# A hybrid decoder layer on eight cores: chunks split 41 and 23, float32 weights kept at first or second use, and row, key and retention work put at other places of a group

## The chip, the cores and the metric

One Trainium2 chip, 8 cores in two dies (cores 0 to 3 and 4 to 7). One program runs on all cores; a register that holds the core's role chooses one of two instruction streams. The metric is the device time of the slowest core in microseconds. Nothing is exchanged between cores.

## The reference, cut to what matters

```python
D_MODEL = 2048; BATCH = 4; SEQ = 8192; RET_HEADS = 8; CHUNK = 128; D_FF = 5632
def swiglu(x, w_gate, w_up, w_down):
    return (jax.nn.silu(x @ w_gate) * (x @ w_up)) @ w_down
...
    h = swiglu(rmsnorm(x, ffn1_pre_g[l]), ffn1_w_gate[l], ffn1_w_up[l], ffn1_w_down[l])
    x = x + 0.5 * rmsnorm(h, ffn1_post_g[l])
    h = rmsnorm(x, mix_pre_g[l])
    z = h @ w_in[l]
    q, k, v, g, u, vs = jnp.split(z, split_at, axis=-1)
    ...
    ret = retention_chunkwise(rotary(q), rotary(k), v)     # a state runs over the chunks of 128
    ret = layernorm_nobias(ret, ret_norm_g) * jax.nn.silu(g)
    sgu = spatial_gating(jax.nn.gelu(u), jax.nn.gelu(vs), sgu_norm_g[l], sgu_w_s[l], sgu_b_s[l])
    x = x + rmsnorm(jnp.concatenate([ret, sgu], -1) @ w_out[l], mix_post_g[l])
    h = swiglu(rmsnorm(x, ffn2_pre_g[l]), ffn2_w_gate[l], ffn2_w_up[l], ffn2_w_down[l])
    x = x + 0.5 * rmsnorm(h, ffn2_post_g[l])
```

Everything but the retention works on each row alone or within a chunk of 128 rows. The retention state of a head goes from chunk to chunk, so a core that takes over in the middle of a sequence needs the state up to there.

## The kernel before, in words

A sequence of 8192 rows is 64 chunks of 128 rows; two cores share a sequence. The even core (role 0, called A here) computes the first 40 chunks whole. The odd core (role 1, B) first goes over the same 40 chunks for the state alone (feed-forward 1, then keys and values and the state: the prefix), and then computes the last 24 chunks whole (the main part). Chunks go in groups of four, one list entry each: `ROLE_A = [4] * 10`, `ROLE_B = [4] * 6`. So A has 10 main groups, B has 10 prefix groups and 6 main groups.

In a group (`program`), feed-forward 1 (`ffn(0, ...)`) makes 44 hidden blocks of 128 (`unit`: gate and up, 32 matmuls with 128x128 weights stationary and the group's rows, 512 columns, moving), then the down projection (`part`: a chunk's 128 rows stationary, 512 weight columns moving, 4 column blocks `cb`). The mixing (`mix`) starts with the gating values (`tm_first`, `sgu_ln`), then for i = 0 to 3 two heads at a time: keys (`k_block`), values (`v_block`), the keys turned back to rows (`k_flush`), queries, gates (`g_block`), with the retention of the two heads before in four steps between them (`ret_ab`, `ret_c`, `ret_d`); then gating (`sgu_mm`, `u_block`) and the output projection. Then feed-forward 2. Each core's weights are float32 in memory. A bf16 tile of 1.049 MB is one entry of the list `wq`; a main group has 168 entries and a prefix group 76, or 164 and 74 whole tiles, since the last entry of each column block of the down projection is half a tile. They are streamed through six slots `WS` in order; a slot is asked for again as soon as TensorE has read it (`w_free`, `w_pump`, `w_issue`). A tile's first use reads its 2.097 MB of float32 with a casting transfer on POOL's queue and stores the bf16 tile to a scratch array from SP's queue; every later use loads the scratch copy from SP's queue.

Between the parts stands a boundary of three steps for each chunk tt: `S1` (the residual sum), `S2` (square sum, root, and the normalised rows `XNTOK`, on ScalarE), `S3` (16 transposes on TensorE, and two VectorE multiplications that write `XNT`). `XNTOK` has two buffers. `class Boundary` (and `mid.s1`, `mid.s2`, `mid.s3`) says when each is put into the stream. Each engine runs its stream in order, so what decides is the order in which the Python code emits steps: no planner is used. After a mixing, the first four hidden blocks of feed-forward 2 are done by halves of the group, chunks 0 and 1 first (`halves`), so that they can start before the rows of chunks 2 and 3 are ready. The rows of the next group are made inside feed-forward 2 (`dhooks`: a load to `XST` and `S2` ahead of a column block, `S3` behind it). At the start, all constants share one semaphore (`const`), and each of the four first chunks goes through `S2`, `S3` in turn; the gating weights (`sgu_weights`) are loaded one by one when block 8 of the first group begins.

## Time and profile before

| what | value |
|---|---|
| time, median of 3 runs | 12964.89 us (12958.31 to 12965.4) |
| the profiled execution's own time | 13041.89 us |
| span of its slowest core (core 1, B) | 13040.2 us |
| spans of the other B cores (3, 5, 7) | 12960.8, 12946.9, 12951.7 us |
| spans of the A cores (0, 2, 4, 6) | 12470.5, 12476.9, 12461.9, 12465.2 us |
| busy share on core 1: TensorE, VectorE, ScalarE, GpSimd | 96%, 21%, 16%, 1% |
| moved by DMA on core 1 | 2138.27 MB, mean 164 GB/s |

Read it so: the time is the span of the slowest core, so the four B cores set it, and A has some 490 us to spare. TensorE is busy nearly all the time on all cores. Core 1 is 79 us behind core 3, which runs the same stream.

### The profile page before, as it was taken

To read this page: it belongs to the slowest core of one execution; us is meant where nothing else is said; L and a number is where in the kernel's file an instruction comes from. 1 tells how busy PE (TensorE), PEld (TensorE's weight loads), DVE (VectorE), ACT (ScalarE), POOL (GpSimd) and SP (SyncE) were. 2 spreads that over 40 slices of the span, in tenths; PEclk is the share of its full clock that TensorE was granted. 3 is DMA by queue.
4 is the path that set the end of the run, shared out by engine and by line. 5 is a ranking of instruction groups with operands and counts; after the bars stand their busy time and mean duration, and the time that the engine had idled before them with its cause. 6 is when DMAs were issued, how large, how long until landed. Compare 5 with 4: busy or idle time off the path is not lost.

```text
span 13040.2 us, 160363 instructions; the slowest of 8 cores (12461.9 to 13040.2 us)
## 1 busy us (share of the span) xinstructions
PE 12489.0 (96%) x64712; PEld 6242.9 (48%) x64712; DVE 2730.9 (21%) x4475; ACT 2084.8 (16%) x3457; POOL 174.5 (1%) x280
## 2 busy tenths in 40 slices
PE   6889999999999999999989999999999999999999
PEld 3344444444444444445534554455446445544554
DVE  1021220221202212122201321141114012311321
ACT  1021120210202202111211221021112111210210
POOL 0000000000000000000000000000000000000000
PEclk9999999999999999999999999999999999999988
DMA  9965444444444444446995435434543454344333
GB/s 208 218 186 164 149 159 150 158 164 148 161 149 163 160 151 160 161 153 176 237 275 191 142 139 188 153 133 149 190 150 130 158 182 150 131 165 174 136 126 122
DMA packets 324623, 2138.27 MB, mean 164 GB/s; under 512 B 34736, under 2 KB 36016, under 8 KB 91440
## 3 DMA queue, kind: packets, MB, share of 16 engines
q1 hardware_dynamic: 254592, 1807.86, 39.6%
q0 software_dynamic: 60224, 285.23, 10.2%
q10 hardware_dynamic: 9072, 34.82, 0.9%
q8 instruction: 530, 8.68, 0.3%
q14 instruction: 205, 1.68, 0.0%
HBM read 2102.60 MB, written 197.13 MB: 176 GB/s over the span
## 4 chain that ended last, share of the span: by engine, by line
PE 86%; DMA 7%; DVE 4%; issue 2%; ACT 1%; DVEq 0%; ACTq 0%; POOLq 0%; POOL 0%; SPq 0%
PE PS L295 85%; DMA WS<-wu 3%; DMA WS<-wd 2%; PE PS L430 1%; DMA sd<-WS 1%; DVE XNT L433 0%; ACT XNTOK L417 0%; DVE Xs L447 0%; DVE REG L643 0%; DVE REG L645 0%; DVE REG L641 0%; DMA REG<-sgu_w 0%; DVE REG L433 0%; DMA XST<-x 0%; DVE RST L713 0%
## 5 line engine op out<-in xcount | busy, mean ns | idle before, releaser
L295 PE MATMUL PS<-XNT,WS 128*128 128x512 bf16 (+1 forms) x22016 | 4770.8, 380 | 164.6 <-DVE XNT L433 92.5
L295 PE MATMUL PS<-WS,REG 128*128 128x512 bf16 (+1 forms) x18560 | 3752.4, 365 | 71.8 <-DMA WS<-wd 69.8
L295 PEld LDWEIGHTS PS<-XNT,WS 128*128 128x128 bf16 x22016 | 2191.6, 100 | 2689.9 <-issue 441.1
L295 PE MATMUL PS<-REG,WS 128*128 128x512 bf16 x14080 | 3063.5, 381 | 19.2 <-DVE REG L433 13.5
L295 PEld LDWEIGHTS PS<-WS,REG 128*128 128x128 bf16 x18560 | 1828.3, 99 | 1977.7 <-issue 195.8
L295 PEld LDWEIGHTS PS<-REG,WS 128*128 128x128 bf16 x14080 | 1381.2, 98 | 1696.0 <-issue 51.9
L508 DVE TENSOR_TENSOR REG<-PS,REG 128x512 bf16<-128x512 f32 (+1 forms) x992 | 672.1, 679 | 5926.1 <-PE PS L295 5909.9
L506 ACT ACTIVATE REG<-PS 128x512 f32<-128x512 f32 (+1 forms) x992 | 579.9, 586 | 5882.4 <-PE PS L295 5871.6
L479 DVE TENSOR_TENSOR REG<-PS,GS 128x512 f32<-128x512 f32 x448 | 308.5, 690 | 2904.4 <-PE PS L295 2902.1
L482 ACT ACTIVATE REG<-PS 128x512 f32<-128x512 f32 x448 | 266.6, 596 | 3108.7 <-PE PS L295 1939.2
L295 PE MATMUL PS<-WS,XNT 128*128 128x256 bf16 x5632 | 630.6, 273 | 15.0 <-DMA WS<-win 11.7
L295 PEld LDWEIGHTS PS<-WS,XNT 128*128 128x128 bf16 x5632 | 549.2, 98 | 81.5 <-issue 16.5
L417 ACT ACTIVATE XNTOK<-Xs,ST 128x2048 bf16<-128x2048 f32 x132 | 264.3, 2002 | 229.8 <-DVE ST L416 229.8
L430 PE MATMUL PS<-IDB,XNTOK 128*128 128x128 bf16 x2432 | 172.7, 228 | 116.5 <-ACT XNTOK L417 74.5
L412 ACT ACTIVATE XNTOK<-Xs 128x2048 bf16<-128x2048 f32 x132 | 250.4, 1897 | 16.4 <-DMA Xs<-x 16.4
L430 PEld LDWEIGHTS PS<-IDB,XNTOK 128*128 128x128 bf16 x2432 | 155.8, 102 | 136.9 <-issue 127.6
L447 DVE SCALAR_TENSOR_TENSOR Xs<-REG,ST,Xs 128x2048 f32<-128x2048 f32 x88 | 206.9, 2351 | 9.5
L641 DVE TENSOR_TENSOR REG<-PS,COS 128x512 f32<-128x512 f32 x176 | 121.3, 689 | 407.0 <-PE PS L295 406.1
L433 DVE TENSOR_TENSOR XNT<-PS,GP_mpre 128x1024 bf16<-128x1024 bf16 x128 | 156.2, 1220 | 95.8 <-PE PS L430 86.0
L647 DVE TENSOR_TENSOR REG<-REG 128x512 bf16<-128x512 f32 x176 | 121.8, 692 | 18.7 <-DVE REG L645 0.5
L645 DVE TENSOR_TENSOR REG<-PS,SSG 64x512 f32<-64x512 f32 x176 | 120.5, 685 | 18.6 <-DVE REG L643 0.5
L643 DVE TENSOR_TENSOR REG<-PS,SSG 64x512 f32<-64x512 f32 x176 | 122.0, 693 | 2.4
(97 smaller groups left out, 2285.6 us busy)
## 6 DMA issues: line engine op xcount, KB each, us to landing
WS<-sg SPq DMA_DIRECT2D x440, 1024.0 KB, 5.0
WS<-su SPq DMA_DIRECT2D x440, 1024.0 KB, 5.4
WS<-sd SPq DMA_DIRECT2D x400, 1024.0 KB, 5.0
WS<-sin_ SPq DMA_DIRECT2D x200, 1024.0 KB, 5.9
Xs<-x POOLq DMA_DIRECT2D x64, 1024.0 KB, 11.1
WS<-wg POOLq DMA_DIRECT2D x44, 1024.0 KB, 32.0
WS<-wu POOLq DMA_DIRECT2D x44, 1024.0 KB, 35.6
sg<-WS SPq DMA_DIRECT2D x44, 1024.0 KB, 10.9
```

What stands on the lines that cost most here:

```text
L295: A("pe", lambda e, o=out, l=lhsT, r=rhs, st=start, sp=stop: e.matmul(o, lhsT=l, rhs=r, start=st, stop=sp), reads=reads, writes=[("ps", ps)])
L412: A("act", lambda e: e.activation(out=xb[:], in_=src, func=AF.Square, accum_out=ST[:, tt:tt + 1]), reads=names, writes=[xn, ("s2", tt)])
L417: A("act", lambda e: e.activation(out=xb[:], in_=src, func=AF.Copy, scale=ST[:, 8 + tt:9 + tt]), reads=names + [("r2", tt)], writes=[xn])
L430: A("pe", lambda e, pb=pb, k8=k8, kc=kc: e.transpose(out=pb[:, k8 * 128:(k8 + 1) * 128], in_=xb[:, kc * 128:(kc + 1) * 128], identity=IDB[:]),
L433: A("dve", lambda e, pb=pb, half=half: e.tensor_tensor(out=xt[:, half * 8:(half + 1) * 8, tt * 128:(tt + 1) * 128], in0=pb.rearrange("p (a ...
L447: A("dve", lambda e: e.scalar_tensor_tensor(out=dst, in0=H[:, tt, :], scalar=ST[:, 52 + tt:53 + tt], in1=Xs[:, tt, :], op0=ALU.mult, op1=A ...
L479: A("dve", lambda e: e.tensor_tensor(out=H[:, tt, cb * 512:(cb + 1) * 512], in0=PS[bk][:], in1=GS[:, cb * 512:(cb + 1) * 512], op=ALU.mult ...
L482: A("act", lambda e: e.activation(out=SILU[tt % 2][:], in_=PS[bk][:], func=AF.Square, accum_out=ST[:, 16 + tt * 4 + cb:17 + tt * 4 + cb]), ...
L506: A("act", lambda e: e.activation(out=SILU[si][:, 0:n], in_=PS[pg][:, 0:n], func=AF.Silu), reads=[("ps", pg)], writes=kSILU[si])
L508: A("dve", lambda e: e.tensor_tensor(out=ACTT[:, j, a:z], in0=PS[pu][:, 0:n], in1=SILU[si][:, 0:n], op=ALU.mult), reads=[("ps", pu)] + kSI ...
L643: A("dve", lambda e: e.tensor_tensor(out=RB[i][0:64, 0:w], in0=PS[b][64:128, 0:w], in1=SSG[0:64, 0:w], op=ALU.mult), reads=[("ps", b), "SS ...
L647: A("dve", lambda e: e.tensor_tensor(out=dstT[:, h, 0:w], in0=RA[i][:, 0:w], in1=RB[i][:, 0:w], op=ALU.add), reads=kRA[i] + kRB[i], writes ...
```

## The change

The chunks are split 41 and 23, in groups of four and three (A: eight of four, three of three; B: the prefix in the same eleven groups, then five of four and one of three). A weight tile's first use still casts from float32, but only every third new tile is stored then; the others are read from float32 a second time at their second use and stored then, and loaded from scratch from the third use on. At the start, the constants that the first rows need get a semaphore of their own, the gating weights come in one transfer, the first rows go two chunks ahead, and the first feed-forward begins by halves. In `mix`, `k_flush` stands behind the queries, `ret_d` behind the next keys (or the next `u_block`, or `sgu_mm`). At the boundary to feed-forward 2 the steps stand one output block earlier, three weight pairs instead of two are done by halves, and the last chunk's `S3` for the next group stands inside the last column block. In the prefix, `S2` stands one block earlier.

```diff
-ROLE_A = [4] * 10
-ROLE_B = [4] * 6
+ROLE_A = [4] * 8 + [3] * 3
+ROLE_B = [4] * 5 + [3]
...
-        touched = set()
+        uses = {}
+        stored = set()
+        firsts = [0]
...
-            if key in touched:
+            if key in stored:
                 dma("sp", dst, src, "ws%d" % slot, reads=[("scr", key)], writes=[("ws", slot)])
             else:
-                touched.add(key)
+                again = key in uses
+                uses[key] = True
+                firsts[0] += 0 if again else 1
                 wf = wtile(WF, key)
                 A("pool", lambda e, o=dst, i=wf: e.dma_start(out=o, in_=i, max_dma_last_dim=8192),
                   writes=[("ws", slot)], dma_sem="wc%d" % slot)
-                dma("sp", src, dst, "sv%d" % slot, reads=[("ws", slot)], writes=[("scr", key)])
+                if again or firsts[0] % 3 == 0:
+                    stored.add(key)
+                    dma("sp", src, dst, "sv%d" % slot, reads=[("ws", slot)], writes=[("scr", key)])
...
-                for b in range(2):
+                for b in range(3):
                     sl.append((w_get(("g", f, b)), w_get(("u", f, b))))
                 for hi, (c0, c1, before) in enumerate(halves):
-                    for j in range(4):
+                    for j in range(6):
...
                     for tt in range(nt):
+                        if ("mid", tt) in dhooks:
+                            dhooks[("mid", tt)]()
...
                 k_block(i, nt)
+                if i > 1:
+                    ret_d(2 * i - 4, nt)
+                    ret_d(2 * i - 3, nt)
                 if i > 0:
                     ret_ab(2 * i - 2, nt)
                     ret_ab(2 * i - 1, nt)
                 v_block(i, nt)
+                proj_fm(i, nt, lambda b, cc, i=i: rotary(b, 2 * i + cc, nt, QT, kQT(2 * i + cc)))
                 k_flush(i, nt)
-                proj_fm(i, nt, lambda b, cc, i=i: rotary(b, 2 * i + cc, nt, QT, kQT(2 * i + cc)))
...
                 g_block(i, nt)
-                if i > 0:
-                    ret_d(2 * i - 2, nt)
-                    ret_d(2 * i - 1, nt)
...
+            after = {}
             for tt in range(nt):
...
+                k = 2 * tt + 1
+                after.setdefault(k, []).append(lambda tt=tt: mid.s1(tt))
+                after.setdefault(min(k + 1, 2 * nt - 1), []).append(lambda tt=tt: mid.s2(tt))
+            for k in range(2 * nt):
+                tt, cb = k // 2, 2 + k % 2
+                if k == 2 * nt - 2:
+                    mid.s3(0)
...
+                h_evac(b, tt, cb)
+                if k == 2 * nt - 2 and nt > 2:
+                    mid.s3(1)
+                for fn in after.get(k, []):
+                    fn()
...
+        S2(0)
+        if n0 > 1:
+            S2(1)
+        S3(0, "f1pre")
+        if n0 > 2:
+            S2(2)
+        if n0 > 1:
+            S3(1, "f1pre")
+        if n0 > 3:
+            S2(3)
...
-                halves = [(0, 2, {0: lambda m=mid2: m.s3(1), 2: lambda m=mid2: m.s3(2)}),
-                          (2, nt, {0: lambda m=mid2, nt=nt: m.s3(nt - 1)})]
+                halves = [(0, 2, {2: lambda m=mid2: m.s3(2), 5: lambda m=mid2, nt=nt: m.s3(nt - 1)}), (2, nt, {})]
...
                 if nn == 4:
-                    dh[("post", 3)] = lambda: S3(3, "f1pre")
+                    dh[("mid", nt - 2)] = lambda: S3(3, "f1pre")
```

The order of TensorE's instructions in the mixing of a main group of four, before. `PS<-XNT,WS` of 32 is one projection block (keys, queries or gates), `PS<-WS,XNT` of 64 the values, `PS<-IDB,REG` the `k_flush` of two heads, `PS<-REG` a step of the retention, `PS<-IDF,REG` the `ret_d` of two heads:

```order
L295 MATMUL PS<-XNT,WS 128x512 x32
L295 MATMUL PS<-WS,XNT 128x256 x64
L658 MATMUL PS<-IDB,REG 128x128 x8
L295 MATMUL PS<-XNT,WS 128x512 x96
L295 MATMUL PS<-REG 128x128 x16
L295 MATMUL PS<-WS,XNT 128x256 x64
L658 MATMUL PS<-IDB,REG 128x128 x8
L295 MATMUL PS<-XNT,WS 128x512 x32
L295 MATMUL PS<-REG 128x128 x16
L295 MATMUL PS<-XNT,WS 128x512 x32
L733 MATMUL PS<-IDF,REG 128x128 x8
```

The same place of the changed kernel:

```order
L296 MATMUL PS<-XNT,WS 128x512 x32
L296 MATMUL PS<-WS,XNT 128x256 x64
L296 MATMUL PS<-XNT,WS 128x512 x32
L673 MATMUL PS<-IDB,REG 128x128 x8
L296 MATMUL PS<-XNT,WS 128x512 x64
L296 MATMUL PS<-REG 128x128 x16
L296 MATMUL PS<-WS,XNT 128x256 x64
L296 MATMUL PS<-XNT,WS 128x512 x32
L673 MATMUL PS<-IDB,REG 128x128 x8
L296 MATMUL PS<-REG 128x128 x16
L296 MATMUL PS<-XNT,WS 128x512 x64
L748 MATMUL PS<-IDF,REG 128x128 x8
```

A projection block of 32 now stands between the values and `k_flush`, and two of them (gates, next keys) instead of one between `ret_c` and `ret_d`.

TensorE at the boundary from the output projection (`PS<-WS,REG` with 256 columns) to feed-forward 2 (`PS<-XNT,WS`), before. `PS<-IDB,XNTOK` of 16 is the `S3` of one chunk:

```order
L295 MATMUL PS<-WS,REG 128x256 x480
L430 MATMUL PS<-IDB,XNTOK 128x128 x16
L295 MATMUL PS<-WS,REG 128x256 x32
L430 MATMUL PS<-IDB,XNTOK 128x128 x16
L295 MATMUL PS<-XNT,WS 128x256 x64
L430 MATMUL PS<-IDB,XNTOK 128x128 x16
L295 MATMUL PS<-XNT,WS 128x256 x64
L430 MATMUL PS<-IDB,XNTOK 128x128 x16
L295 MATMUL PS<-XNT,WS 128x256 x128
L295 MATMUL PS<-XNT,WS 128x512 x1280
```

And in the changed kernel:

```order
L296 MATMUL PS<-WS,REG 128x256 x448
L443 MATMUL PS<-IDB,XNTOK 128x128 x16
L296 MATMUL PS<-WS,REG 128x256 x32
L443 MATMUL PS<-IDB,XNTOK 128x128 x16
L296 MATMUL PS<-WS,REG 128x256 x32
L296 MATMUL PS<-XNT,WS 128x256 x64
L443 MATMUL PS<-IDB,XNTOK 128x128 x16
L296 MATMUL PS<-XNT,WS 128x256 x96
L443 MATMUL PS<-IDB,XNTOK 128x128 x16
L296 MATMUL PS<-XNT,WS 128x256 x224
L296 MATMUL PS<-XNT,WS 128x512 x1216
```

The transposes of chunks 0 and 1 moved ahead of the last output blocks, those of chunks 2 and 3 behind two and five blocks of feed-forward 2, and the part with 256 columns grew from 256 to 384 matmuls.

SP's queue when B's second prefix group begins, before: only loads, `WS<-sg` and `WS<-su`, from scratch.

```order
L292 DMA sin_<-WS 128x4096 x8
L292 DMA WS<-sg 128x4096
L292 DMA WS<-su 128x4096
L292 DMA WS<-sg 128x4096
L292 DMA WS<-su 128x4096
```

And in the changed kernel, where `sg<-WS` and `su<-WS` are stores that wait for a cast on POOL's queue:

```order
L293 DMA sin_<-WS 128x4096 x3
L293 DMA sg<-WS 128x4096
L293 DMA su<-WS 128x4096
L293 DMA WS<-sg 128x4096
L293 DMA su<-WS 128x4096
L293 DMA sg<-WS 128x4096
L293 DMA WS<-su 128x4096
```

In the second group each load from scratch now stands behind two stores of that queue; three of the first group's eight `win` tiles are stored in place of all eight.

## Rows read from the trace of the kernel before

**Rows 1.** All cores: span and mean granted TensorE clock.

```profile
core 3: 12960.8 us, clock 0.975
```

**Rows 2.** Stretches of core 1, busy us of each engine, clock, DMA: its last group.

```profile
11738.00:13025.00 1287.00, 1259.07 (x6239) 627.23 (x6238) 258.01 (x433) 188.59 (x337) 1.88 (x4) 0.91 0.40 139
```

**Rows 3.** Stretches of core 3 (B), cut at groups; columns as in rows 2.

```profile
64.00:800.00 736.00, 638.09 (x2665) 281.51 (x2666) 104.44 (x154) 85.17 (x132) 50.78 (x74) 0.81 0.96 215
...
800.00:1334.00 534.00, 525.99 (x2688) 256.33 (x2686) 110.16 (x177) 84.58 (x132) 2.11 (x4) 0.99 0.52 156
1334.00:5592.00 4258.00, 4201.77 (x21504) 2048.88 (x21504) 880.38 (x1417) 677.00 (x1057) 16.93 (x32) 0.99 0.45 157
5592.00:6887.00 1295.00, 1199.01 (x6337) 610.35 (x6338) 278.75 (x482) 205.53 (x356) 69.99 (x103) 0.97 0.78 213
8101.00:9316.00 1215.00, 1179.21 (x6304) 607.03 (x6303) 271.14 (x449) 206.30 (x356) 5.59 (x11) 0.98 0.45 155
...
11743.00:12961.00 1218.00, 1174.55 (x6240) 602.72 (x6238) 261.14 (x437) 189.56 (x340) 2.56 (x5) 0.98 0.43 149
```

**Rows 4.** The same of core 0 (A): first group, and the groups from the third on.

```profile
70.00:1545.00 1475.00, 1239.59 (x6214) 619.03 (x6314) 272.96 (x457) 205.53 (x356) 118.77 (x174) 0.92 0.99 239
...
2757.00:12458.00 9701.00, 9380.55 (x49575) 4849.15 (x50366) 2155.68 (x3576) 1632.59 (x2829) 46.51 (x88) 0.98 0.45 155
```

**Rows 5.** TensorE's timeline in the mixing, core 3: start, us, instruction, idle before.

```profile
8644.10 7.07 PE L295 MATMUL PS<-XNT,WS 128*128 128x512 bf16 x32
...
8663.44 1.21 PE L733 MATMUL PS<-IDF,REG 128*128 128x128 f32 x4 [3.37 <-DVE REG L724]
```

**Rows 6.** The same at the boundary to feed-forward 2.

```profile
8841.02 9.49 PE L295 MATMUL PS<-XNT,WS 128*128 128x256 bf16 x64 [6.84 <-DVE XNT L433]
8850.35 1.06 PE L430 MATMUL PS<-IDB,XNTOK 128*128 128x128 bf16 x16
8851.24 7.15 PE L295 MATMUL PS<-XNT,WS 128*128 128x256 bf16 x64
```

**Rows 7.** TensorE's waits in one main group, core 3, 8101 to 9316: total, times, longest.

```profile
PE PS L295 <- DVE XNT L433: 15.9, 3, 6.8
PE PS L733 <- DVE REG L724: 11.6, 4, 3.4
PE PS L658 <- DVE REG L647: 7.2, 2, 4.6
```

**Rows 8.** TensorE's waits in eight prefix groups, core 3, 1334 to 5592.

```profile
PE PS L430 <- ACT XNTOK L417: 39.7, 16, 4.6
```

**Rows 9.** TensorE's timeline at the end of feed-forward 2, core 3.

```profile
9316.02 1.44 PE L295 MATMUL PS<-XNT,WS 128*128 128x512 bf16 x3 [6.72 <-DVE XNT L433]
```

**Rows 10.** The page, costliest groups: line, instruction, count, busy us, mean ns of one.

```profile
L417 ACT ACTIVATE XNTOK<-Xs,ST 128x2048 bf16<-128x2048 f32 x132 | 264.3, 2002 | 229.8 <-DVE ST L416 229.8
...
L412 ACT ACTIVATE XNTOK<-Xs 128x2048 bf16<-128x2048 f32 x132 | 250.4, 1897 | 16.4 <-DMA Xs<-x 16.4
...
L447 DVE SCALAR_TENSOR_TENSOR Xs<-REG,ST,Xs 128x2048 f32<-128x2048 f32 x88 | 206.9, 2351 | 9.5
L641 DVE TENSOR_TENSOR REG<-PS,COS 128x512 f32<-128x512 f32 x176 | 121.3, 689 | 407.0 <-PE PS L295 406.1
L433 DVE TENSOR_TENSOR XNT<-PS,GP_mpre 128x1024 bf16<-128x1024 bf16 x128 | 156.2, 1220 | 95.8 <-PE PS L430 86.0
```

**Rows 11.** DMA of core 3, 200 to 600: queue, packets, MB written, share of 16 engines.

```profile
q0 software_dynamic: 11483, 44.22, 75.3%
q1 hardware_dynamic: 6054, 43.04, 26.9%
```

**Rows 12.** The same of core 0, 1000 to 1500.

```profile
q0 software_dynamic: 17443, 68.62, 70.6%
```

**Rows 13.** Timeline of the start, core 3.

```profile
25.52 0.37 SPq L292 DMA_DIRECT2D sg<-WS  x1
...
42.30 1.87 PE L430 MATMUL PS<-IDB,XNTOK 128*128 128x128 bf16 x16 [42.30 <-DMA BST<-sgu_b]
```

More of the change, by code:

```diff
@@ L361, in program, with cload, close_lot @@
         cl = []
-        def cload(out, in_, name, eng="act"):
-            dma(eng, out, in_, "const", writes=[name])
-            cl.append((name, sc.ops[-1].id))
+        def cload(out, in_, name, sem):
+            dma("act", out, in_, sem, writes=name if isinstance(name, list) else [name])
+            cl.append((name, sem, sc.ops[-1].id))
+        def close_lot(sem):
+            last = max(i for _, q, i in cl if q == sem)
+            for nm, q, _ in cl:
+                if q == sem:
+                    for k in (nm if isinstance(nm, list) else [nm]):
+                        sc.lw[k] = last
         def load_x(ch, tt, dst=None, names=None):
@@ L376, in program @@
         w_pump()
-        cload(IDB[:], C_IDB[:], "IDB")
+        cload(IDB[:], C_IDB[:], "IDB", "const")
         for k_ in ("f1pre", "mpre", "f2pre"):
-            cload(GPRE[k_][:], GTP[k_][:], "GPRE" + k_)
-        cload(INVF[:], C_INVF[:], "INVF")
-        cload(TAB[:], C_TAB[:], "TAB")
-        cload(IDF[:], C_IDF[:], "IDF")
-        cload(MASK[:], C_MASK[:], "MASK")
-        cload(RETG[:], G_RET[:], "RETG")
-        cload(SGUG[:], G_SGU[:], "SGUG")
-        cload(BST[:].rearrange("p a b -> p (a b)"), SGU_B.partition_broadcast(128), "BST")
-        for nm, _ in cl:
-            sc.lw[nm] = cl[-1][1]
+            cload(GPRE[k_][:], GTP[k_][:], "GPRE" + k_, "const")
+        close_lot("const")
+        cload(INVF[:], C_INVF[:], "INVF", "const2")
+        cload(TAB[:], C_TAB[:], "TAB", "const2")
+        cload(IDF[:], C_IDF[:], "IDF", "const2")
+        cload(MASK[:], C_MASK[:], "MASK", "const2")
+        cload(RETG[:], G_RET[:], "RETG", "const2")
+        cload(SGUG[:], G_SGU[:], "SGUG", "const2")
+        cload(WSG, SGU_W.rearrange("g p c -> p g c"), kWSG, "const2")
+        cload(BST[:].rearrange("p a b -> p (a b)"), SGU_B.partition_broadcast(128), "BST", "const2")
+        close_lot("const2")
         A("dve", lambda e: e.memset(EPST[:], EPS), writes=["EPST"])
@@ L522, in ffn @@
                             w_free(2)
-                b0 = 2
+                b0 = 3
             for b in range(b0, 22):
@@ L829, in mix @@
             u_block(0, nt)
+            ret_d(4, nt)
+            ret_d(5, nt)
             ret_ab(6, nt)
@@ L839, in mix @@
             u_block(2, nt)
+            sgu_mm(6, nt)
+            sgu_mm(7, nt)
             ret_d(6, nt)
             ret_d(7, nt)
-            sgu_mm(6, nt)
-            sgu_mm(7, nt)
             u_block(3, nt)
@@ L860, in mix @@
             sl = [w_get(("out", 4 + q)) for q in range(4)]
+            after = {}
             for tt in range(nt):
[L862 to L878 removed]
+                k = 2 * tt + 1
[5 more added lines that the diff above has]
+                    mid.s3(0)
+                b = ps_next()
+                for q in range(2):
+                    out_mm(sl[(cb - 2) * 2 + q], tt, b, q * 256)
+                    if tt == nt - 1:
+                        w_free(1)
+                h_evac(b, tt, cb)
[13 more added lines that the diff above has]
+            S2(3)
         use_b = False
@@ L899, in program @@
             else:
-                ffn(0, "f1post", nt, XNT, lambda c: [("XNT", c)], None, hooks, {}, mid)
+                begin = None
+                if gi == 0 and nt > 2:
+                    begin = [(0, 2, {1: lambda: S3(2, "f1pre"), 2: lambda nt=nt: [S3(t, "f1pre") for t in range(3, nt)]}), (2, nt, {})]
+                ffn(0, "f1post", nt, XNT, lambda c: [("XNT", c)], begin, hooks, {}, mid)
             if kind == "p":
@@ L908, in program @@
                     load_x(nch + tt, tt)
+                done = 0
                 for i in range(4):
+                    if i == 0:
+                        S2(0)
+                        if nn > 1:
+                            S2(1)
+                    elif i + 1 < nn:
+                        S2(i + 1)
                     k_block(i, nt)
-                    if i < nn:
-                        S2(i)
                     if i > 0:
                         k_flush(i - 1, nt)
-                    if 0 < i <= nn:
-                        S3(i - 1, "f1pre", (XNTB, kXNTB))
-                for t in range(3, nn):
-                    S3(t, "f1pre", (XNTB, kXNTB))
+                    if i < nn:
+                        S3(i, "f1pre", (XNTB, kXNTB))
                 k_flush(3, nt)
@@ L951, in fin, with post3 @@
                 dma("pool", Y[o:o + 128, :], H[:, tt, :], "st%d" % tt, reads=kH(tt))
-            old = dh.get(("post", 3))
-            def post3(nt=nt, old=old, nxt=nxt):
-                if old is not None:
-                    old()
+            def post3(nxt=nxt):
                 if nxt is not None:
```

23 lines of the change are left out of this document (3 added, 20 removed).

## The prediction, made before the changed kernel ran

> **What bounds the kernel now.** First the table of cores: the four B cores set the time. Core 1 is slowest, but only through its last group, 1287 us at a granted clock of 0.91 [rows 2], where core 3 takes 1214 a group at 0.98. So I count on core 3: 12960.8 us [rows 1] and 1.7 outside the span (13041.89 - 13040.2), 12962.5; the median of the runs is 12964.9. Busy shares next: TensorE 96%, no other engine over 21%. So the time is TensorE's own work and its waits, and the stretches by group [rows 3] show where they lie. Eight prefix groups take 4258 us, 532.3 each; the first takes 736 (it starts at 64), with DMA at 0.96. Main groups take 1214, their first 1295, with DMA at 0.78. A's first group takes 1475 with DMA at 0.99, its last eight 9701, 1213 each [rows 4].
>
> Pace: 32 matmuls of 512 columns take 7.07 us [rows 5], 64 of 256 columns 7.15, 16 of 128 columns 1.06 [rows 6]. Less the last one's tail these are 216, 109 and 56 ns a step, a straight line in the columns. Put on the counts of a group it gives 1165 us for a main group and 522.6 for a prefix group. What is left, 49 and 10 us, is waits and the clock after them. In a main group TensorE waits 15.9 us for `XNT`, 11.6 for the retention's rows and 7.2 for rotated keys [rows 7], and after each long wait it works at 1.2 GHz for a while (64 matmuls took 9.49 us behind a wait, 7.15 otherwise [rows 6], so 2.3 more). In prefix groups it waits 39.7 us over eight for `XNTOK` [rows 8].
>
> **The split.** No row has 384 columns; a matmul of them could cost from 109 ns (256 columns) to 216 (512). The line gives 163, and with three points on it I take that. A prefix group has 1536 matmuls of 512 columns (331.8 us); the rest, 190.8, goes with the chunks. With three chunks: 1536 x 0.163 + 0.75 x 190.8 = 393, with 9 of waits 402. A main group of three: 3136 x 0.163 + 0.75 x (1165 - 677) = 876, 874 as the last.
>
> **Mixing.** `k_flush` moves behind a query block: 7.07 us of matmuls cover the 7.2 of waits and the transposes between them, and 0.4 stays. `ret_d` waits up to 3.4 us behind one block [rows 5]; a second block of 6.9 covers it with 3 over. Heads 6 and 7 only get 0.4 us (two `sgu_mm`) more ahead; of their wait (at least 11.6 - 3 x 3.4) I leave 1.6. VectorE, where `ret_d`'s multiplication now stands behind the keys' rotation, is busy 271 of 1215 us [rows 3].
>
> **Boundary to feed-forward 2.** Today's 15.9 us are 6.84 ahead of its first block [rows 6], 6.72 ahead of the next group [rows 9] and 2.3 ahead of the second halves. I walked VectorE and ScalarE through the new order with today's durations (residual sum 2.35, square 1.9, copy 2.0, an `S3` twice 1.22 [rows 10]). At an output block every 3.5 us, the residual sum of chunk 2 ends only as the last output block starts, and VectorE has the multiplications of chunks 0 and 1 behind it in its line. So the first block still waits, some 5.7 us. The second halves begin 21 us after the first instead of 14 and wait no more. The next group's last `S3` goes ahead of two chunks' matmuls, 12 us: its 6.7 goes to nothing; if that cover fails it is 6.7 again.
>
> A main group then has 5.7 + 1.6 + 0.4, one loss of 2.3 to the clock and 4 for what I don't see: 1165 + 14 = 1179. Bounds: 1168 (no wait at the boundary) and 1190 (one more wait with its clock). In a group of three the steps of two chunks no longer fit under the output blocks: I take 20 of waits, 894 as B's last. In prefix groups VectorE's 32 us for the keys (eight rotations of four times 0.69, four `S3` [rows 10]) meet 31 us of TensorE, so most of the wait stays: 531.
>
> **Weights.** The first group is bound by DMA: 44.22 MB cast and 43.04 MB stored in 400 us [rows 11]. A cast costs 0.753 x 400 / 42.2 = 7.1 us of the 16 engines and a store 0.269 x 400 / 41.0 = 2.6, where TensorE needs 6.93 a tile (32 matmuls). Later, when the odd cores no longer cast, core 0's cast costs 0.706 x 500 / 65.4 = 5.4 [rows 12]. New: three tiles are three casts and one store, and in the second group two casts, two stores and a load. Both are 2.447 MB of memory traffic a tile (2.097 read, a third of 1.049 stored), where it was 3.146. Two groups are 148 tiles. Bounds: below, all hidden behind TensorE; above, (3 x 7.1 + 2.6) / 3 = 8.0 us a tile. I take the traffic of the bound stretch, (2 x 44.22 + 43.04) MB in 400 us, 329 GB/s, since all eight cores cast then, as in rows 11's stretch: 2.447 / 0.329 = 7.4 us a tile. 148 x 7.4 = 1100, with 30 for rows and constants (10 MB) and 25 in which all slots are full: the second group ends at 1155, not at 1334. Below: the first weight is there at 25 (SP's store waits for it), the transposes no longer wait until 42 for `sgu_b` [rows 13], six tiles are done at 84, then 481 + 10 + 532: 1107. Above: 148 x 8.0 + 55 = 1240.
>
> The HBM Reference of the Trainium skill (Specifications) gives 716 GB/s for the two cores of a domain, 358 each. By it a tile would take 2.447 / 0.358 = 6.8 us, less than TensorE's 6.93, and the sum would be 48 us lower; the trace shows 329 while all cores cast.
>
> SP's queue now has loads behind stores that wait for casts. A slot is asked for four tiles (27.7 us) ahead; only where the casts take longer is the load late, and that is in the price above.
>
> In the main part the first group's 90 new tiles come while A only loads: 3 x 5.4 + 2.6 = 18.8 us for three tiles against 20.8 of TensorE. Hidden, but where four tiles are held at once some come late; 14 us: 1193. In the group behind it 8: 1187.
>
> **The sum, core 3.** To the second group's end 1334 -> 1155: -179. Prefix 4258 -> 6 x 531 + 3 x 402 = 4392: +134. First main group 1295 -> 1193: -102. The rest 4 x 1214 + 1218 = 6074 -> 1187 + 2 x 1179 + 1176 + 894 + 16 of tail = 5631: -443. 12962.5 - 590 = 12372. For A: first group until 1300 (it casts beside B till 1155), second 1195, six of 1179, three of 898, 16: 12279, 90 less.
>
> **Rivals.**
> - *The clock falls (slower).* With fewer gaps on all cores, the granted clock could stay where core 1's last group had it: 0.91, 6.0% longer than 1214 [rows 2, 3]. On the whole, 12372 x 1.06 = 13110. It decides from 5% on, a mean of about 0.93. For it: 0.81 in core 3's first group. Against it: 0.97 to 0.99 in all its others, with eight cores dense [rows 3]. TensorE: Matmul & The Clock Gate of the Trainium skill (Part 1, Seeing it yourself) tells of a limiter that holds 13/16 of the clock once three cores of a die run dense matmuls; by that rule all groups would have been there, and this trace has it only in parts of those two.
> - *The second use costs as the first did.* Two groups at today's 9.5 us a tile (400 / 42.2): 148 x 9.5 + 55 = 1461, 306 more: 12680. For it: the second group's casts bring their stores along, as now. Against it: a third less traffic.
> - *The waits stay.* VectorE and ScalarE work in order, and the moved steps may wait there behind others: 35 us in five groups, 12550. For it: the boundary is tight by my own walk.
> - *384 columns cost as 512.* 53 ns x (3 x 1536 + 3136) = 410: 12780. Against it: the line.
>
> **The numbers.** The forecast 0.72; waits stay 0.13; second use 0.06; clock 0.04; columns 0.03; else (A as the bound) 0.02. Range: 1107 to 1240 for the start, 1168 to 1190 in four groups, 20 us for the groups of three, added up -112 and +149, and the near part of the waits rival: 12260 to 12540. A measurement tells a change of 0.2% (26 us) from none. Faster 0.95, same 0.01, slower 0.04.
>
> **What would show it.** The second prefix group's end near 1155, DMA near 1.0 until then; prefix groups of three at 402; no TensorE wait over 2 us for the retention's rows or the rotated keys; one wait near 6 us ahead of feed-forward 2 and none ahead of the next group; the first main group under 1200; A's span some 90 us below B's. I am wrong if the first two groups end after 1250, if groups of three take over 440 or 930, or if a new line stands among TensorE's waits in the main groups.

## The result, and the profile after

The changed kernel takes 12565.8 us (median of four runs, 12562.0 to 12569.8) where the kernel before takes 12964.9 beside it: the ratio of the means is 0.9694, 95% interval 0.9675 to 0.9713. It is faster, but 194 us short of the forecast 12372, and 26 us outside the range. Some timed runs were disturbed, in several experiments most of them, so every time here and below is the median of the undisturbed runs, and of e6, e7 and e10 that of the one least disturbed run.

The table of cores shows the same order as before: B cores set the time, and core 3 is still a fair one to read [rows 1].

```profile
core 0: 12358.2 us, clock 0.990
...
core 3: 12543.3 us, clock 0.987
...
core 7: 12568.1 us, clock 0.987
```

Stretches of core 3 in the changed kernel, cut at its groups (busy us of TensorE, its weight loads, VectorE, ScalarE, GpSimd, then the granted clock, the DMA share and GB/s): the two first prefix groups, six of four, three of three; three lines of main groups; the last group of three. They answer to [rows 3].

```profile
43.00:648.00 605.00, 538.71 (x2889) 276.41 (x2890) 108.92 (x164) 90.08 (x142) 53.57 (x78) 0.96 0.97 192
648.00:1230.00 582.00, 532.43 (x2690) 257.96 (x2689) 109.94 (x177) 85.31 (x132) 34.60 (x51) 0.97 0.92 226
1230.00:4434.00 3204.00, 3150.65 (x16108) 1532.15 (x16106) 656.40 (x1059) 504.49 (x787) 12.16 (x23) 0.99 0.47 156
4434.00:5699.00 1265.00, 1201.77 (x7229) 697.20 (x7230) 262.15 (x479) 206.32 (x344) 5.27 (x10) 0.98 0.56 196
5699.00:6891.00 1192.00, 1171.41 (x6394) 612.56 (x6393) 273.52 (x472) 206.26 (x355) 67.95 (x99) 0.99 0.71 176
6891.00:8086.00 1195.00, 1170.41 (x6368) 610.99 (x6366) 270.56 (x451) 207.16 (x358) 49.21 (x73) 0.99 0.73 211
8086.00:9263.00 1177.00, 1165.64 (x6370) 609.43 (x6369) 270.52 (x451) 206.48 (x358) 6.33 (x12) 1.00 0.45 161
11614.00:12543.00 929.00, 881.61 (x5609) 536.39 (x5607) 208.65 (x398) 155.66 (x306) 3.83 (x8) 0.98 0.54 196
```

Set against the forecast's sum, term by term (core 3, us):

| stretch | forecast | measured | miss |
|---|---|---|---|
| end of the second prefix group | 1155 | 1230 | +75 |
| six prefix groups of four | 3186 | 3204 | +18 |
| three prefix groups of three | 1206 | 1265 | +59 |
| first and second main group | 2380 | 2387 | +7 |
| three main groups of four (8086 to 11614) | 3534 | 3528 | -6 |
| last group of three, with the tail | 910 | 929 | +19 |

That is 172 of the 194; the rest is that cores 5 and 7 end up to 25 us behind core 3, and 12 and 18 us of that are there at the end of the second group. So the main groups of four came out as forecast, and the miss sits in the first two groups and the groups of three, with a little in the other prefix groups.

TensorE's waits in the first two groups, 40 to 1230 (what it waited for: us in total, times, longest). The transfer-bound waits for `wd` and `wu` are in the tile price of the forecast; the two largest are not, the next group's rows (`XNTOK`) and one load from scratch (`sin_`):

```profile
PE PS L443 <- ACT XNTOK L430: 40.8, 4, 30.2
PE PS L296 <- DMA WS<-sin_: 16.1, 1, 16.1
PE PS L296 <- DMA WS<-wd: 14.5, 12, 5.0
PE PS L296 <- DMA WS<-wu: 10.7, 12, 1.4
```

The same view of the six prefix groups of four and of the three of three. Before, `XNTOK` was the wait of a prefix group [rows 8]; now in groups of four it is `L673`, `k_flush` waiting for rotated keys, and in groups of three it is both:

```profile
PE PS L673 <- DVE REG L662: 33.8, 11, 4.5
...
PE PS L443 <- ACT XNTOK L430: 3.7, 6, 1.0
...
PE PS L443 <- ACT XNTOK L430: 35.1, 9, 7.4
PE PS L673 <- DVE REG L662: 26.6, 16, 4.6
```

And of one main group, 8086 to 9263. [Rows 7] had 15.9, 11.6 and 7.2 here; the retention's rows (`L748`) are down to 1.4 and the rotated keys (`L673`) to 0.3:

```profile
PE PS L443 <- ACT XNTOK L430: 4.6, 2, 4.1
PE PS L296 <- DVE XNT L446: 2.6, 1, 2.6
PE PS L296 <- ACT REG L519: 1.9, 1, 1.9
PE PS L748 <- DVE REG L739: 1.4, 1, 1.4
PE PS L673 <- DVE REG L662: 0.3, 1, 0.3
```

TensorE's timeline at that group's boundary and at its end (start, us, instruction, idle before): 2.58 where 6.84 stood [rows 6], and the next group begins with no wait [rows 9].

```profile
8799.18 7.15 PE L296 MATMUL PS<-XNT,WS 128*128 128x256 bf16 x64 [2.58 <-DVE XNT L446]
...
9262.92 7.29 PE L296 MATMUL PS<-XNT,WS 128*128 128x512 bf16 x33
```

### The profile page after: what moved, and what is told of

Its sections match the earlier page's. It is cut to its first block, busy times and chain, and to the rows that moved or that the text cites. A ratio compares the mean times of both kernels' runs of the same rounds, so it can differ in the third digit from the quotient of the medians.

```text
span 12568.1 us, 164663 instructions; the slowest of 8 cores (12355.6 to 12568.1 us)
## 1 busy us (share of the span) xinstructions
PE 12151.1 (97%) x66400; PEld 6355.2 (51%) x66400; DVE 2705.9 (22%) x4559; ACT 2085.4 (17%) x3507; POOL 252.2 (2%) x390
## 4 chain that ended last, share of the span: by engine, by line
PE 87%; DMA 6%; DVE 3%; issue 2%; ACT 2%; ACTq 0%; DVEq 0%; SPq 0%; POOLq 0%; POOL 0%; another core or an unknown queue 0%
PE PS L296 86%; DMA WS<-wu 1%; DMA WS<-wd 1%; DMA WS<-su 1%; PE PS L443 1%; DMA WS<-wg 1%; DMA WS<-sin_ 1%; DMA WS<-win 0%; ACT XNTOK L425 0%; DVE REG L658 0%; DMA Xs<-x 0%; DVE REG L660 0%; ACT XNTOK L430 0%; DVE REG L656 0%; DVE REG L446 0%
## 5 line engine op out<-in xcount | busy, mean ns | idle before, releaser
L296 PE MATMUL PS<-XNT,WS 128*128 128x512 bf16 (+3 forms) x22720 | 4461.3, 359 | 45.9 <-DVE XNT L446 15.7
L296 PE MATMUL PS<-WS,REG 128*128 128x512 bf16 (+1 forms) x18256 | 3662.1, 363 | 29.1 <-DMA WS<-wd 18.3
L296 PE MATMUL PS<-REG,WS 128*128 128x512 bf16 (+1 forms) x15488 | 3150.0, 367 | 36.5 <-DVE REG L446 15.6
L296 PEld LDWEIGHTS PS<-WS,REG 128*128 128x128 bf16 x18256 | 1790.9, 98 | 1878.1 <-issue 49.9
L296 PEld LDWEIGHTS PS<-REG,WS 128*128 128x128 bf16 x15488 | 1521.0, 98 | 1659.7 <-issue 78.8
L521 DVE TENSOR_TENSOR REG<-PS,REG 128x512 bf16<-128x512 f32 (+2 forms) x1054 | 674.9, 642 | 5621.1 <-PE PS L296 5573.6
L519 ACT ACTIVATE REG<-PS 128x512 f32<-128x512 f32 (+2 forms) x1054 | 585.3, 558 | 5617.6 <-PE PS L296 5579.0
L656 DVE TENSOR_TENSOR REG<-PS,COS 128x512 f32<-128x512 f32 (+1 forms) x184 | 120.7, 656 | 100.4 <-PE PS L296 100.4
L429 DVE RECIPROCAL ST<-ST 128x1 f32<-128x1 f32 x151 | 24.2, 160 | 517.0 <-ACT ST L427 516.6
L675 ACT ACTIVATE REG<-PS,TAB 128x512 bf16<-128x512 bf16 (+1 forms) x136 | 84.7, 657 | 268.9 <-PE PS L673 247.9
L662 DVE TENSOR_TENSOR REG<-REG 128x512 bf16<-128x512 f32 (+1 forms) x184 | 121.9, 663 | 19.2
## 6 DMA issues: line engine op xcount, KB each, us to landing
Xs<-x POOLq DMA_DIRECT2D x64, 1024.0 KB, 11.5
```

What stands on the lines that cost most here:

```text
L296: A("pe", lambda e, o=out, l=lhsT, r=rhs, st=start, sp=stop: e.matmul(o, lhsT=l, rhs=r, start=st, stop=sp), reads=reads, writes=[("ps", ps)])
L519: A("act", lambda e: e.activation(out=SILU[si][:, 0:n], in_=PS[pg][:, 0:n], func=AF.Silu), reads=[("ps", pg)], writes=kSILU[si])
L521: A("dve", lambda e: e.tensor_tensor(out=ACTT[:, j, a:z], in0=PS[pu][:, 0:n], in1=SILU[si][:, 0:n], op=ALU.mult), reads=[("ps", pu)] + kSI ...
L656: A("dve", lambda e: e.tensor_tensor(out=RA[i][:, 0:w], in0=PS[b][:, 0:w], in1=COS[:, 0:w], op=ALU.mult), reads=[("ps", b), "COS"], writes ...
L662: A("dve", lambda e: e.tensor_tensor(out=dstT[:, h, 0:w], in0=RA[i][:, 0:w], in1=RB[i][:, 0:w], op=ALU.add), reads=kRA[i] + kRB[i], writes ...
```

## Experiments

Each but e8 (the kernel before with one part) is the changed kernel with one edit, until e11. Times stand against 12565.8. They come from three series: the kernel before took 12960 beside e1 to e4, 12963 beside e5 to e8 and 12975 beside e9 to e12, where it took 12965 beside the changed kernel. So some 10 us between series are not told from none.

**e1: the split undone.**

```diff
-ROLE_A = [4] * 8 + [3] * 3
-ROLE_B = [4] * 5 + [3]
+ROLE_A = [4] * 10
+ROLE_B = [4] * 6
```

> The changed kernel with the split of before (40 and 24 chunks, groups of four only); all else as changed. By the trace of the changed kernel, core 3: eight prefix groups of four after the first two instead of six of 534 and three of 421 (-195), and a last main group of four, some 1174, instead of one of three, 915 (+259). My theory (groups of three cost more than their matmuls, 421 for 393 and 915 for 874): B about 12607 against 12543, so the time rises by only some 64 us, and A falls to some 11960. Rival (a group of three costs only its matmuls, and the loss lies elsewhere): the split would be worth 3 x 28 + 40 more, so the time would rise by some 180 us.

Measured 12636.0, +70, ratio 0.9745 (0.9726 to 0.9765), as the theory had it. In the changed kernel the split is worth 70 us; A ends at 11955 and B at 12625, so with 40 and 24 A idles for 670 us.

**e8: the split alone, in the kernel before.** The same two lines, the other way.

> The kernel before with the new split alone. My theory: a prefix group of three costs some 418 and the main group of three some 935 with its tail 16: 6 x 532 + 3 x 418 for 8 x 532 (+189) and 951 for 1218 (-267): B 12880, A some 12790. Rival (groups of three cost only their matmuls): B 12790 or less.

Measured 12872.0, 91 under the kernel before beside it: B as expected. A is the miss: core 0's span is 12865.6 where 12790 was expected, because a group of three costs A 942 us in the old order, 33 over three quarters of its 1212. So the split alone would have been used up, with A and B level; it is the other parts (306 us on top) that make room on A again.

**e5: tiles stored at first use again.**

```diff
-                if again or firsts[0] % 3 == 0:
+                if True:
```

> The changed kernel with every weight tile stored at its first use, as before the change; all else as changed. My theory (a tile with its store takes 9.5 us where all cores cast, 7.7 where only B does, against 7.5 and 6.0 with a third of the stores): the first prefix group ends near 760 instead of 648, the second takes 534 instead of 582, the first main group some 1262 instead of 1192, the second 1177 instead of 1195: +116 in all, about 12680. Rival (the second use only moves the cost to the next group): within 25 us of the changed kernel.

Measured 12700.6, +135, ratio 0.9798 (0.9776 to 0.982). In the stretches of its core 3 the first group is at 746, 141 longer than in the changed kernel, and the second at 538, 44 shorter; the first main group, at 1261, is 69 longer:

```profile
45.00:791.00 746.00, 585.35 (x2889) 287.27 (x2890) 109.25 (x165) 90.47 (x142) 50.82 (x74) 0.90 0.98 218
791.00:1329.00 538.00, 526.46 (x2689) 255.72 (x2688) 109.93 (x177) 85.07 (x132) 2.11 (x4) 0.99 0.51 155
```

So the second use as cast is paid in the second group, and gives back three times as much in the first: less traffic in all, as the forecast had it.

**e6: mixing, boundary and last `S3` in the old order.** `k_flush`, `ret_d`, the `mid` steps, `halves` and the last `S3` go back to the places that they had.

```diff
                 k_block(i, nt)
-                if i > 1:
-                    ret_d(2 * i - 4, nt)
-                    ret_d(2 * i - 3, nt)
...
-                    dh[("mid", nt - 2)] = lambda: S3(3, "f1pre")
+                    last3 = lambda: S3(3, "f1pre")
...
```

> The changed kernel with the order of before in the mixing, at the boundary to feed-forward 2 and for the last row step of the next group; split, stores, start and prefix as changed. My theory (the placements took 36 us from a main group of four: 1214 to 1177): main groups back at 1213 or so, the group of three some 25 longer: +205, about 12770; A, with eight main groups of four, +350, about 12710. Rival (the placements only moved waits, and the shorter groups come from elsewhere): under 60 us.

Measured 12769.4, +204. In its group from 8163 to 9380 the waits of [rows 7] are back: 16.1 for `XNT`, 11.3 for the retention's rows, 6.9 for rotated keys; the group takes 1217 instead of 1177. So this part of the change does what it says, at the price forecast.

**e2: another order in the groups of three.** `S2` stands right behind `S1` there, `S3` of chunks 1 and 2 half a chunk into what follows, and feed-forward 2 begins on chunk 0 alone.

```diff
-                        if tt >= 1:
+                        if nt == 3:
+                            mid.s2(tt)
+                        elif tt >= 1:
...
-            if nt > 1:
+            if nt > 1 and nt != 3:
...
+            if nt == 3:
+                halves = [(0, 1, {1: lambda m=mid2: m.s2(2), 2: lambda m=mid2: m.s3(1), 5: lambda m=mid2: m.s3(2)}), (1, 3, {})]
```

> The changed kernel with the row steps of groups of three alone placed otherwise: S2 of a chunk right behind its S1, the transposes of chunks 1 and 2 half a chunk into the first projection, and feed-forward 2 begun on chunk 0 alone. My theory (TensorE waits there for ScalarE's rows: 4.1 and 7.6 us at the end of feed-forward 1, 6.2, 6.7 and 3.2 at its other boundary, and the clock after them): prefix groups of three 421 -> about 409, the last main group 915 -> about 893, B some 58 us shorter, A (three main groups of three) some 70. Rival (a tile every 5.2 us is too fast for the weight stream): no group of three gets shorter by more than 3 us.

Measured 12541.4, -24, ratio 0.9675 (0.9655 to 0.9694). Groups of three went from 421.4 to 416.4 in the prefix and from 915 to 904, without the tail, at the end. The waits of its three prefix groups show why it is not more: `XNTOK` is down from 35.1 to 6.6, but 17.3 appear for `XNT`, VectorE's multiplication behind the transposes:

```profile
PE PS L296 <- DVE XNT L446: 17.3, 4, 5.6
PE PS L443 <- ACT XNTOK L430: 6.6, 6, 2.0
```

The direction is shown by the groups themselves (three times 5 and 11 us), the size was half missed: the step is late by its whole chain (square sum, rows, transposes, multiplication), so letting go of one link shows the next.

**e7: the prefix's old order.** `S2` one key block later, `S3` behind the next block.

```diff
-                    if i == 0:
-                        S2(0)
-                        if nn > 1:
-                            S2(1)
-                    elif i + 1 < nn:
-                        S2(i + 1)
+                    if i < nn:
+                        S2(i)
...
-                    if i < nn:
-                        S3(i, "f1pre", (XNTB, kXNTB))
+                    if 0 < i <= nn:
+                        S3(i - 1, "f1pre", (XNTB, kXNTB))
...
```

> The changed kernel with the order of before for the next group's rows in the prefix (S2 behind the key block, S3 a block later). My theory (the new order costs the prefix, since the first transposes wait a block earlier for rows that are loaded late and VectorE is the bound of this stretch): prefix groups of four 534 -> 532, the waits of 30 and 9 us in the first two groups some 7 us shorter each: 20 to 30 us less. Rival (the placement makes no difference there): within 8 us.

Measured 12543.3, 22 less. In four of its groups (2293 to 4421) `XNTOK` is waited for 15.4 us, where the changed kernel has 2.6 (2304 to 4439), but rotated keys only 1.9, where that has 24.2:

```profile
PE PS L443 <- ACT XNTOK L430: 15.4, 7, 4.4
...
PE PS L673 <- DVE REG L662: 1.9, 1, 1.9
```

The new order of the prefix moved the wait and made it larger (26.8 us for the two together, 17.3 in e7).

**e3: the next group's rows from ScalarE's queue**, to free them from the casts on POOL's.

```diff
...
-                    load_x(nch + tt, tt)
+                    load_x(nch + tt, tt, eng="act")
```

> The changed kernel, but in prefix groups the rows of the next group are loaded from ScalarE's queue instead of POOL's, where they stand behind the casts. My theory (the 30.2 us wait in the first group and the 9.2 in the second are rows that come late): first group 605 -> about 577, second 582 -> about 574, time 30 to 38 us shorter. Rival (both groups are bound by DMA whatever comes first, so a wait there only moves): under 10 us.

Measured 12645.2, +79: a miss. ScalarE reaches the issue only behind its evictions, and now every prefix group waits: in four of four (2304 to 4439) 27.1 us for `XNTOK` instead of 2.6.

In the first group the wait fell from 30.2 to 11.5, but the group only from 605 to 597. That left open whether the late rows cost anything there.

**e10: the same load, still on POOL's queue, but issued earlier.**

```diff
-                tm_first((8, 9, 10, 11), nt, mid, hv)
                 for tt in range(nn):
                     load_x(nch + tt, tt)
+                tm_first((8, 9, 10, 11), nt, mid, hv)
```

> Only the place of the load of the next group's x rows in the first groups is changed: it is issued on POOL's queue ahead of the mixing's first part instead of behind it, so fewer casts stand ahead of it. Theory (TensorE's 30.2 us wait for XNTOK in the first group and 9.2 us in the second come from rows that land late behind casts): both waits shrink to under 10 us together, and the time falls by 10 to 35 us, to about 12540. Rival (the first group waits for the cast stream as a whole, so that a wait removed returns at the weights, as it did when ScalarE issued the rows: 605 to 597 with the wait at 11.6): 0 to 10 us.

Measured 12541.6, -24. The waits for `XNTOK` in the first two groups of core 3 fall from 40.8 to 1.4, the first group from 605 to 582, and the second ends at 1209 instead of 1230. The wait for `sin_` stays, at 16.7. So the late rows did cost, 21 us.

**e4: the stores later in SP's queue.** A store is issued four tiles behind its cast, so that loads go ahead of it.

```diff
+        held = []
...
+            w_store(i - 4)
...
-                    dma("sp", src, dst, "sv%d" % slot, reads=[("ws", slot)], writes=[("scr", key)])
+                    held.append((i, src, dst, slot, key))
...
```

> The changed kernel with each store to scratch put four tiles later in SP's queue, so that loads from scratch no longer stand directly behind stores that wait for casts. My theory (the 16.1 us wait for a scratch tile in the second group is such a load): the second prefix group 582 -> about 566, and 5 to 10 us less in the second main group: time 15 to 25 us shorter. Rival (DMA bound): under 5 us. It can also get slower, if a late store holds a slot past its next use: then waits of POOL's casts for stores appear.

Measured 12550.8, -15, ratio 0.968 (0.966 to 0.9699), little more than the series differ. The wait for `sin_` is gone from core 3's second group, which takes 568 instead of 582, but the first takes 622 instead of 605, with 36.1 us for `XNTOK`: the second ends at 1235, and core 3's span is 12549.1, no better. What gain there is came on other B cores. Alone it trades one wait for the other.

**e9: the gating's constants from SP's queue.**

```diff
...
-        cload(WSG, SGU_W.rearrange("g p c -> p g c"), kWSG, "const2")
-        cload(BST[:].rearrange("p a b -> p (a b)"), SGU_B.partition_broadcast(128), "BST", "const2")
+        cload(WSG, SGU_W.rearrange("g p c -> p g c"), kWSG, "const2", "sp")
+        cload(BST[:].rearrange("p a b -> p (a b)"), SGU_B.partition_broadcast(128), "BST", "const2", "sp")
```

> Only where the two constants of the gating (WSG and BST) are issued is changed: from SP's queue instead of ScalarE's. Theory (the start was mis-sized by ScalarE being held 18.62 us while it issued BST): ScalarE issues nothing long ahead of its first transpose copies, the FFN of the first group begins some 10 to 18 us earlier than 43 us, and the time falls by 10 to 18 us, to about 12550. Rival (the first group is bound by the transfers, 97% busy, which begin at the same time either way): the FFN begins earlier but the group ends where it did, and the time changes by 5 us or less.

Measured 12574.7, no gain: the rival was right. Feed-forward 1 begins at 25 instead of 43 us, the wait for `XNTOK` is still 30.3, and the group ends at 651 instead of 648.

**e11: e2, e4, e9 and e10 together** (and in groups of three `S2` of chunk 1 behind the first `S3`).

> The changed kernel with four mends: groups of three without the half-chunk waits, scratch stores four tiles later in SP's queue, x rows issued ahead of the mixing's first part, and the gating's constants from SP's queue. If the excess over the forecast is what was named (groups of three 24 us as measured alone, scratch load behind stores 14 as measured alone, rows some 15, start some 10), the time falls by about 60, to some 12500 (12470 to 12520). Rival (what is mended in the first two groups only uncovers the transfers, which bind them): no more than the 24 of the groups of three and the 14 of the stores, 12525 to 12545.

Measured 12470.5, 95 under the changed kernel and better than expected. Core 3's second group ends at 1173, 57 earlier, where the single edits gave 21 (e10) and nothing: with e4 and e9 it ended 6 and 10 later, as much as a run varies (e2, which leaves these two groups as they were, ended them 9 later). On cores 5 and 7 it ends 62 and 72 earlier. The stretch that shows why is the one in which the changed kernel waited 30 us for rows and the one behind it. First the changed kernel's core 3, then that of e11:

```profile
580.00:620.00 40.00, 9.81 (x47) 4.86 (x45) 5.71 (x11) 9.00 (x9) 0.00 (x0) 0.62 1.00 282
620.00:648.00 28.00, 20.88 (x154) 11.68 (x153) 25.56 (x34) 13.03 (x16) 1.42 (x2) 0.93 0.73 167
```

```profile
580.00:622.00 42.00, 34.47 (x232) 18.68 (x231) 31.27 (x44) 22.34 (x25) 2.34 (x4) 0.92 1.03 227
622.00:650.00 28.00, 27.39 (x142) 12.91 (x143) 10.48 (x35) 3.08 (x4) 1.40 (x2) 0.93 0.94 234
```

While TensorE waits for rows, the six slots fill and POOL issues no cast from 575 to 622; behind the wait the DMA share is 0.73, in the one resource that binds this stretch. In e11 it stays at 0.94 and over. Over the whole stretch up to the end of the second group, first the changed kernel, then e10 and e11:

```profile
0.00:1230.00 1230.00, 1074.87 (x5610) 537.62 (x5611) 225.19 (x351) 189.89 (x287) 94.86 (x143) 0.96 0.95 209
```

```profile
0.00:1209.00 1209.00, 1079.20 (x5610) 537.89 (x5611) 225.18 (x351) 189.68 (x287) 94.89 (x143) 0.97 0.97 212
```

```profile
0.00:1173.00 1173.00, 1075.63 (x5609) 537.44 (x5610) 225.22 (x351) 189.68 (x287) 94.87 (x143) 0.98 0.99 218
```

Core 3 moves 256 to 257 MB until then in each of these runs, and the DMA share orders their ends: 0.94 and 0.95 in e9, e4 and the changed kernel (1240, 1235, 1230), 0.97 in e10 (1209), 0.99 in e11 (1173). Share times length is 1161 to 1173 us in all five. So the transfers are the same work, and most of the 57 us is time in which they stood idle. Whether two of the three edits would do was not tried.

**e12: e11 with the prefix's old order.**

> As e11_all_mends, and the order of work in the first groups is that of the kernel before again. If the new order of the first groups is itself a loss (some 20 us when it alone was put back), the time is about 20 below that of e11_all_mends. Rival (the loss came from the late rows, which the mends have taken away): within 5 us of e11_all_mends.

Measured 12445.2, 25 less again: the rival fell, the loss is not one of late rows. It is the fastest version run here: 12443.5 and 12446.8, some 530 us under the 12975 of the kernel before beside it. Its core 3: first two groups, three of three, last group.

```profile
28.00:621.00 593.00, 544.92 (x2888) 279.73 (x2888) 109.22 (x164) 89.52 (x142) 53.60 (x78) 0.97 0.99 191
621.00:1169.00 548.00, 531.03 (x2688) 257.42 (x2688) 110.25 (x177) 85.01 (x132) 34.61 (x51) 0.98 0.99 248
...
4370.00:5603.00 1233.00, 1194.37 (x7226) 692.58 (x7227) 262.95 (x479) 204.85 (x343) 5.27 (x10) 0.99 0.57 201
...
11518.00:12419.00 901.00, 877.14 (x5610) 533.94 (x5608) 204.80 (x394) 157.67 (x305) 3.38 (x7) 0.99 0.57 200
```

## Why the prediction was wrong, step by step

**The split and its columns: right.** The changed kernel's feed-forward in a group of three has a row of its own, the first with 384 columns:

```profile
4599.76 68.58 PE L296 MATMUL PS<-REG,WS 128*128 128x384 bf16 x421
```

68.58 / 421 is 163 ns, as the line gave. The rival of 512-column cost is out.

**"With three chunks: ... with 9 of waits 402" and "I take 20 of waits, 894": the first step that failed.** Over the 393 that the matmuls need a group took 421.4, so 28 of waits and clock, not 9; the main one took 915 over 874, so 41, not 20. The mechanism is in the rows: the timeline of TensorE at the end of feed-forward 1 in a group of three has two waits for ScalarE's rows.

```profile
4783.78 1.48 PE L443 MATMUL PS<-IDB,XNTOK 128*128 128x128 bf16 x16 [4.08 <-ACT XNTOK L430]
...
4796.48 1.87 PE L443 MATMUL PS<-IDB,XNTOK 128*128 128x128 bf16 x16 [7.38 <-ACT XNTOK L430]
```

I walked the boundary's chain for four chunks, and scaled by three quarters what was left over; but the chain of one chunk is as long as before and has fewer blocks over it. For the main group I did write that the steps of two chunks no longer fit, and gave it half of what that costs; the prefix group has the same boundary behind feed-forward 1, and I gave it no more than a group of four. e2 and e11 took away part (416 and 415 a prefix group); e12, with the old prefix order, comes to 411 and 901, 9 and 7 above the forecast, and what those are stays open.

**"The second group ends at 1155": the second step that failed, in its sum and not in its pace.** DMA of core 3 from 200 to 560 (queue, packets, MB written, share) answers to [rows 11]; it stops at 560 because the next group's rows then come through the same queue as the casts:

```profile
q0 software_dynamic: 13257, 51.02, 88.8%
q1 hardware_dynamic: 2448, 17.83, 12.3%
```

And among its issues from 400 to 700 (queue, count, KB each, median us from issue to landing), these rows:

```profile
Xs<-x POOLq DMA_DIRECT2D x4, 1024.0 KB, 39.2
```

51.02 MB are 48.6 tiles in 360 us, 7.4 a tile, which was the forecast. Read and written it is (2 x 51.02 + 17.83) / 360 = 333 MB per ms, or GB/s, and 329 was taken. The HBM Reference of the Trainium skill (Specifications) gives 358 a core where two share a domain; this stretch, at a DMA share of 1.01, does not come to that, so the measured pace stands. What failed is that I counted tiles alone and asked SP's and POOL's queues only whether a tile comes late. The next group's rows are those four transfers on POOL's queue, behind the casts; a scratch load stands on SP's queue behind stores that wait for casts. I had even written that such a load is late where casts are slower than TensorE, and put it "in the price above", which prices a stream that never stops. Each such wait stops the stream, since no slot comes free. With the waits taken away the group ended at 1173 (e11) and 1169 (e12): 57 and 61 of the 75 us are the stops. The other 14 to 18 fit load that I did not count: core 3 moves 385 MB until then, with a cast counted by what it reads, where 148 tiles at 2.447 and my 10 MB of rows and constants make 372. At 329 GB/s 385 MB take 1170, with nothing left over for full slots. Core 0 (A) missed at the same place: its first two groups end at 2578 and not 2495, its span is 12358 and not 12279, so it lost nothing behind them. A ended some 200 us below B, not 90.

The early start, which stood in the lower bound, went wrong too: feed-forward began at 43 and not at 25. The timeline of core 3's first instructions has ScalarE held while it issues one transfer, so its first row copies came late:

```profile
8.42 18.62 ACTq L293 DMA_DIRECT2D BST<-sgu_b  x1
...
33.33 1.87 PE L443 MATMUL PS<-IDB,XNTOK 128*128 128x128 bf16 x16 [33.33 <-ACT XNTOK L430]
```

But e9 shows that this costs nothing by itself: the transfers bind the group from the start, and the time comes back as waits.

**"Most of the wait stays: 531" in the prefix: the third.** Measured 534. The timeline of VectorE and TensorE in the keys of one such group shows the price:

```profile
2263.86 7.07 PE L296 MATMUL PS<-XNT,WS 128*128 128x512 bf16 x32
2263.93 0.16 DVE L429 RECIPROCAL ST<-ST 128x1 f32<-128x1 f32 x1 [4.48 <-ACT ST L427]
2264.04 0.69 DVE L656 TENSOR_TENSOR REG<-PS,COS 128x512 f32<-128x512 f32 x1
...
2292.02 0.38 PE L673 MATMUL PS<-IDB,REG 128*128 128x128 bf16 x4 [3.26 <-DVE REG L662]
```

`S2` of chunk 1 now stands ahead of the first keys. One step of it, the reciprocal, is VectorE's, which waits 4.48 us there for ScalarE, and only then comes to the first rotation (`L656`), when TensorE is already in its second block of keys. VectorE stays behind to the end, and the last `k_flush` waits for it. In e7 the first rotation waits for TensorE alone:

```profile
2256.87 0.69 DVE L656 TENSOR_TENSOR REG<-PS,COS 128x512 f32<-128x512 f32 x1 [15.25 <-PE PS L296]
```

I counted VectorE's 32 us against TensorE's 31, and not when VectorE may begin. On core 3 the nine prefix groups behind the first two are 18 us shorter in e7 than in the changed kernel, and 26 in e12 than in e11; a group of four takes 532 in e7, so the order is 2 of the 3 us.

**Mixing, boundary, next group's `S3`: right.** 1177 against 1179, e6 by itself +204. The one wait of 5.7 that the walk left at the boundary is there as three, of 4.1, 2.6 and 1.9. First main group 1192 against 1193. The second, 1195, was put at 1187; TensorE waits 12.8 us for tiles there. e11 had 1186 and e12 1196 with the same stores, so what moves it stays open.

**The rivals.** "The waits stay" gave 12550, near the measured time but by another road: it put the loss in the main groups, which lost nothing. Its mechanism, a moved step that waits behind others, did come, but in the prefix. The second use does not cost 9.5 a tile: the second group's 74 took 582 us with their waits, 7.9 each, and 548 in e12, 7.4. The clock did not fall: it is 0.96 to 1.00 in every group of core 3, and the first group came from 0.81 to 0.96. TensorE: Matmul & The Clock Gate of the Trainium skill (Part 1, Seeing it yourself) has 13/16 for three dense cores of a die; no group of core 3 ran there, with eight cores dense, so the measurement stands.

**The range** missed by 26 us because all misses of weight had one sign. The start's 75 lay within its bound (85 up); but the four groups of three had 20 between them and missed by 78, and the six prefix groups of four had none and missed by 18. Of my signs of being wrong the first two did not show (1230; 421 and 915), and the new lines in a main group are small (4.6 us for `XNTOK`, 1.9 for ScalarE's `REG`): the misses added up without any one of them crossing its mark.

## What to carry to other kernels

When a group gets smaller, work out the chain of one chunk against the blocks that are left over it; do not scale the waits. In a stretch that transfers bind, look for whatever stops the stream, in every queue that carries it: single mends only swap one wait for another there, and the gain came here when the last of them was gone (21 us by the best single edit and none by two others, 57 together). A step moved ahead on one engine is paid on the engine that runs it in order: ask what stood there before.

## What the runs showed of the hardware

ScalarE was held 18.62 us while it issued one broadcast load, `BST<-sgu_b` (20.60 on core 0, 18.26 on core 5), where the kernel before issued the same load in 0.52 us at about the same time, 7.72 us after the start; eleven issues ahead of it took 0.38 to 0.83 each. What differs is the load of `sgu_w` in one piece just ahead of it in ScalarE's queue. By itself that is not enough: in e11 the same two loads go out in the same order from SP's queue, with nothing ahead of them, and the second takes 0.58 us:

```profile
3.10 0.58 SPq L293 DMA_DIRECT2D BST<-sgu_b  x1
```

Whether it is the load of `sgu_w` together with the ten issues ahead of it was not tried.
